# A hybrid decoder step on one core: the RWKV output projection cut into three token ranges, two of them placed among the last tile's steps

### What is the reference?

```python
proj = rms_norm(x) @ w_in                       # q, k, v, RWKV columns, gates g_att and g_rwkv
o_att = merge_groups(outs, lses)                # three head groups, weighted by their softmax denominators -> 256 wide
y_att = o_att @ w_attn_out                      # 256 -> 1024
o_rwkv, ... = rwkv7_time_mix(...)               # per-token recurrence, group norm, bonus, gate -> 512 wide
y_rwkv = o_rwkv @ w_rwkv_out                    # 512 -> 1024
merged = sigmoid(g_att) * y_att + sigmoid(g_rwkv) * y_rwkv
x = x + merged @ w_o
```

### What was edited?

The RWKV projection's input is no longer loaded whole behind the last tile. Pieces of token ranges 0 and 1 (tokens 0 to 687) need only tiles 0 to 5, so their input is loaded by SyncE while tile 7 runs, and split inside tile 7's steps. Range 2 gets tiles up to 6 and the samples by a load, and tile 7's part is written by `finished(NT - 1)` straight into the same SBUF buffer `or2`. The 24 pieces run in the order `RO_ORDER`: first ranges 0 and 1 of the first three blocks, then range 2 of these, then the rest block by block. Pieces 0 to 4 stand among the last attention unit's steps, pieces 5 to 11 behind them, and the other 12 are shared out over the nine merge turns (`IN_TURN` on TensorE, `OUT_TURN` on VectorE). The pieces use six banks in turn (`O_BANKS`) and the turned merges banks 0 and 1. The gates have a ring of three buffers; the first three blocks and all merge inputs are loaded by SyncE. The first `w_o` piece waits for `mlo` block by block instead of for all eight. Two counting semaphores (`n_scaled`, `n_eps`) are folded into others with the counts moved up, which changes no order.

```diff
+O_BANKS = (2, 3, 4, 7, 6, 5)
+RO_ORDER = ((0, 0), (0, 1), (1, 0), (1, 1), (2, 0), (2, 1), (0, 2), (1, 2), (2, 2), (3, 0), (3, 1), (3, 2)) + \
+    tuple((r, c) for r in range(4, 8) for c in range(3))
+RO_ENDS = tuple(max(j for j, (r, c) in enumerate(RO_ORDER) if r // 2 == n) + 1 for n in range(4))
+GATE_ENDS = tuple(RO_ORDER.index((r, 2)) + 1 for r in range(8)) + tuple(24 + 3 * r + 3 for r in range(8))
+IN_TURN = (1, 1, 2, 1, 2, 1, 2, 1, 1)
+OUT_TURN = (2, 1, 2, 1, 2, 2, 2, 2, 1)
 BL = 32
...
-            weights(B_RO // 2 + 1, first)
+            weights(B_RO // 2 + 1, B_RO // 2 + 2)
+            sp.wait_ge(sem("z_stored"), 16 * 16)
+            sp.wait_ge(sem("mm_att"), 16)
+            sp.wait_ge(sem("o_free"), 16 * 7)
+            for n in range(2):
+                sp.dma_start(orl[:, n].bitcast(F32), orwT[:, :, n * PC:(n + 1) * PC]).then_inc(sem("or_loaded"), 16)
+            for n in range(2):
+                sp.dma_start(gring[n][:], gT_v[n + KD]).then_inc(sem(f"gate_loaded{n}"), 16)
+
+            def load_attended(g):
+                sp.dma_start(mo[:, :, g], ao[g, 0:S].rearrange("(t p) c -> p t c", p=P)).then_inc(sem("mo_loaded"), 16)
+
+            sp.wait_ge(sem("o_free"), 16 * 8)
+            sp.dma_start(or2[:, :, 0:7 * P - 2 * PC], orwT[:, :, 2 * PC:7 * P]).then_inc(sem("or2_loaded"), 16)
+            sp.dma_start(or2[:, :, S - 2 * PC:PC], orwT[:, :, S:T]).then_inc(sem("or2_loaded"), 16)
+            sp.wait_ge(sem("a_max"), 18)
+            sp.wait_ge(sem("pe_tile"), step("mm_y", NT - 1))
+            load_attended(0)
+            load_attended(1)
+            sp.wait_ge(sem("mm_att"), 24)
+            sp.dma_start(gring[2][:], gT_v[2 + KD]).then_inc(sem("gate_loaded2"), 16)
+            for s in range(2):
+                sp.wait_ge(sem(f"ao_stored{s}"), 256)
+            load_attended(2)
+            sp.dma_start(mo9[:, 0], ao[:, S:T].rearrange("g p c -> p g c")).then_inc(sem("mo_loaded"), 16)
+            weights(B_RO // 2 + 2, first)
 
...
+                if i == NT - 1:
+                    act.wait_ge(sem("or_loaded"), 32)
+                    for n in range(2):
+                        nc.scalar.activation(orh[:, n], orl[:, n].bitcast(F32), ACT.Copy).then_inc(sem("or_hi"), 1)
...
+            squared(NT - 1)
             attend(weighed, NT, 0)
-            squared(NT - 1)
             attend(store, NT - 1, 2)
             deviation(NT - 1)
             attend(turned_weights, NT, 0)
+            act.wait_ge(sem("or2_loaded"), 32)
+            act.wait_ge(sem("dve_tail"), step("o_ready", NT - 1))
+            nc.scalar.activation(orh2[:], or2[:], ACT.Copy).then_inc(sem("or_hi"), 1)
             attend(store, NT, 0)
...
+                act.wait_ge(sem("gated"), GATE_ENDS[n - 3])
+                act.dma_start(gring[n % 3][:], gT_v[(n + KD) % N_GA]).then_inc(sem(f"gate_loaded{n % 3}"), 16)
+
+            def residual(k):
+                act.dma_start(stage[:, k % 2], xT_c[k]).then_inc(sem(f"res_loaded{k % 2}"), 16)
+
+            for n in range(3, 6):
+                load_gate(n)
...
+                if i == NT - 1:
+                    for n in range(2):
+                        dve.wait_ge(sem("or_hi"), n + 1)
+                        TT_(orl[:, n], orl[:, n].bitcast(F32), orh[:, n].bitcast(F32), ALU.subtract).then_inc(sem("or_lo"), 1)
...
+            def gated(j):
+                n, c = RO_ORDER[j] if j < 24 else (KD + (j - 24) // 3, j % 3)
+                dve.wait_ge(sem(f"gate_loaded{n % 3}"), 16 * (n // 3 + 1))
+                dve.wait_ge(sem("mm_piece"), P_RO + j + 1)
+                piece = ym[:, n % KD, c * PC:(c + 1) * PC]
+                gate, out = gring[n % 3][:, c * PC:(c + 1) * PC], bank[O_BANKS[j % 6]][:, 0:PC]
+                if j < 24:
+                    TT_(piece, out, gate, ALU.mult).then_inc(sem("gated"), 1)
+                    dve.wait_ge(sem("gated"), j + 1)
+                    dve.sem_inc(sem(f"bank_free{j % 2}"), 1)
+                else:
+                    TT_(gate, out, gate, ALU.mult).then_inc(sem(f"bank_free{j % 2}"), 1)
+                    dve.wait_ge(sem(f"bank_free{j % 2}"), (P_RO + j) // 2 + 1)
+                    TT_(piece, piece, gate, ALU.add).then_inc(sem("gated"), 1)
...
+            for j in range(9):
+                gated(j)
+            dve.wait_ge(sem("wkvp_stored"), 32)
+            dve.wait_ge(sem("mo_loaded"), 16 * (G + 1))
             weights(0, mo9, md9, mn9, [NS, 1, G, H])
-            dve.wait_ge(sem("mo_loaded"), 16 * G)
             weights(1, mo, md, mn, [P, NT, G, H])
+            j = 9
             for t in range(9):
-                if t < KD:
-                    gated(t)
                 merge(t)
+                for j in range(j, j + OUT_TURN[t]):
+                    gated(j)
+                j += 1
                 if t:
                     attention_low(t - 1)
             attention_low(8)
-            for n in range(KD, N_GA):
-                gated(n)
-                if n > KD:
-                    merged_low(n - 1 - KD)
...
+            def out_piece(j):
+                if j >= 6:
+                    pe.wait_ge(sem(f"bank_free{j % 2}"), (P_RO + j - 6) // 2 + 1)
+                out, chunk, c = bank[O_BANKS[j % 6]][:, 0:PC], (j - 24) // 3, j % 3
+                if j < 24:
+                    chunk, c = RO_ORDER[j]
+                    pe.wait_ge(sem("or_lo"), c + 1)
+                    hi, lo = (orh2, orl2) if c == 2 else (orh[:, c], orl[:, c])
+                    operand = lambda b, k: (hi, lo)[b][:, k]
+                else:
+                    operand = lambda b, k: (oah, oal)[b][:, k, c * PC:(c + 1) * PC]
+                base, kk = (B_RO, 4) if j < 24 else (B_AO, 2)
+                n, o = chunk // (KD // kk), chunk % (KD // kk)
+                pe.wait_ge(sem("w_split"), base + n + 1)
+                for k in range(kk):
+                    for a, b in parts:
+                        last = pe.matmul(out, wpart[a][:, n % 2, o * kk + k], operand(b, k),
+                                         start=(k == 0 and (a, b) == (0, 0)), stop=(k == kk - 1 and a == 1))
+                last.then_inc(sem("mm_piece"), 1)
...
+            pe.wait_ge(sem("act_tile"), step("u_ready", NT - 1))
+            pe.wait_ge(sem("mm_gq_out"), 4 * NT)
+            pe.wait_ge(sem("dve_tile"), step("s_sum", NT - 1))
+            out_piece(0)
+            out_piece(1)
             variance(NT - 1)
+            out_piece(2)
             attend(turned_weights, NT, 0)
+            out_piece(3)
             attend(attended, NT, 0)
-
...
+            out_piece(4)
+            pe.wait_ge(sem("act_tile"), step("y_dev", NT - 1))
+            for j in range(5, 12):
+                out_piece(j)
...
-                    narrow(B_RO, 4, t + 1, orh, orl)
+                for j in range(j, j + IN_TURN[t]):
+                    out_piece(j)
+                j += 1
...
+            for j in range(24, 48):
+                out_piece(j)
...
+                    rows_piece(r % 2, n, bank[q % 2], (mhi, mlo), None if q else "m_lo")
```

More of the change, by code:

```diff
@@ L694, in _ @@
             pool.wait_ge(sem("qz_ready"), 16 * G)
-            ends = [P_RO + 6 * (n + 1) for n in range(N_RO)] + [P_AO + 12 * (n + 1) for n in range(N_AO)]
+            ends = [P_RO + RO_ENDS[n] for n in range(N_RO)] + [P_AO + 12 * (n + 1) for n in range(N_AO)]
             for n in range(2, N_AO + N_RO + 2):
@@ L1748, in _ @@
             attend(attended, NT, 0)
[L1749 to L1752 removed]
+            dve.wait_ge(sem("or_hi"), 3)
+            TT_(orl2[:], or2[:], orh2[:].bitcast(F32), ALU.subtract).then_inc(sem("or_lo"), 1)
             def weights(n, m, d, x, shape):
@@ L1814, in _ @@
             attention_low(8)
-            for n in range(KD, N_GA):
-                gated(n)
-                if n > KD:
-                    merged_low(n - 1 - KD)
+            for n in range(KD):
+                for c in range(3):
+                    gated(24 + 3 * n + c)
+                if n:
+                    merged_low(n - 1)
             merged_low(KD - 1)
```

199 lines of the change are left out of this document (80 added, 119 removed).

### Where does the old version spend its time?

One profiled execution on the slowest core, in us unless ns is written; L12 is line 12 of the kernel. 1 busy time (PEld: TensorE's weight loads), 2 busy tenths in 40 slices (PEclk: granted clock), 3 DMA queues, 4 the chain that ended last, 5 costly groups with the idle time before them and its releaser, 6 DMA issues.

```text
span 2034.2 us, 31361 instructions
## 1 busy us (share of the span) xinstructions
PE 1892.1 (93%) x12463; PEld 1809.2 (89%) x12463; DVE 1060.9 (52%) x1286; ACT 478.1 (24%) x830; POOL 510.9 (25%) x318
## 2 busy tenths in 40 slices
PE   5999999999998989999937789999999999999998
PEld 5999998777898978888837689999999999999998
DVE  5978316777377756666635756545444545410000
ACT  4221234334130133333421122222222122200000
POOL 2222222222223420010001223232323232333332
PEclk9999999999998998999978899999999999999999
DMA  4221222334773673534232334323332322184221
GB/s 166 83 83 73 84 68 82 129 129 157 231 158 117 189 219 90 137 84 126 73 110 101 125 117 168 109 104 124 114 124 104 111 96 87 64 338 135 73 93 47
DMA packets 170928, 245.26 MB, mean 121 GB/s; under 512 B 59568, under 2 KB 127328, under 8 KB 169824
## 3 DMA queue, kind: packets, MB, share of 16 engines
q1 hardware_dynamic: 118344, 143.67, 22.7%
q10 hardware_dynamic: 52488, 100.22, 14.3%
HBM read 173.52 MB, written 89.13 MB: 129 GB/s over the span
## 4 chain that ended last, share of the span: by engine, by line
PE 78%; DVE 12%; issue 4%; DMA 3%; ACT 2%; SPq 0%; ACTq 0%; DVEq 0%
PE bank L1951 46%; PE bank L2470 12%; PE bank L2034 4%; PE bank L2196 3%; PE bank L2056 2%; PE bank L2398 2%; PE bank L2213 2%; DVE gq L1543 1%; PE bank L2228 1%; PE bank L1971 1%; PE bank L2293 1%; DMA srow<-svec 1%; PE bank L2245 1%; PE bank L2167 1%; DVE nsum L1285 1%
## 5 line engine op out<-in xcount | busy, mean ns | idle before, releaser
L1951 PE MATMUL bank<-ahi,whi 128*128 128x344 f32 x1776 | 577.9, 325 | 5.3 <-ACT stage L948 3.5
L1951 PE MATMUL bank<-ahi,wlo 128*128 128x344 f32 x1776 | 569.1, 320 | 0.0
L1951 PE MATMUL bank<-alo,whi 128*128 128x344 f32 x1776 | 568.6, 320 | 0.0
L648 POOL TENSOR_SCALAR whi<-wraw 128x1024 fp32r<-128x1024 f32 x130 | 154.9, 1192 | 1207.8 <-PE bank L1951 828.5
L1951 PEld LDWEIGHTS bank<-ahi,whi 128*128 128x128 f32 x1776 | 335.6, 189 | 16.8 <-issue 9.6
L1951 PEld LDWEIGHTS bank<-alo,whi 128*128 128x128 f32 x1776 | 335.2, 189 | 2.4 <-issue 2.3
L1951 PEld LDWEIGHTS bank<-ahi,wlo 128*128 128x128 f32 x1776 | 335.2, 189 | 0.0
L650 POOL TENSOR_TENSOR wlo<-wraw,whi 128x1024 fp32r<-128x1024 f32 x130 | 322.6, 2482 | 10.8
L1876 DVE TENSOR_TENSOR ug<-bank,nrs 128x344 f32<-128x344 f32 x132 | 67.9, 515 | 231.0 <-PE bank L1951 230.1
L2470 PE MATMUL bank<-hhi,whi 128*128 128x344 f32 x528 | 168.2, 320 | 1.7 <-DVE yst L1933 1.1
L2470 PE MATMUL bank<-hhi,wlo 128*128 128x344 f32 x528 | 168.0, 319 | 0.0
(11 more groups left out here) (328 smaller groups left out, 3194.3 us busy)
## 6 DMA issues: line engine op xcount, KB each, us to landing
wraw<-in_wst SPq DMA_DIRECT2D x136, 512.0 KB, 3.5
hloT<-hlo_st ACTq DMA_DIRECT2D x22, 516.0 KB, 2.7
hlo<-hloT ACTq DMA_DIRECT2D x22, 516.0 KB, 10.7
gT<-stage ACTq DMA_DIRECT2D x16, 516.0 KB, 4.0
stage<-gT ACTq DMA_DIRECT2D x16, 516.0 KB, 3.3
nq<-nqs SPq DMA_DIRECT2D x16, 512.0 KB, 3.4
nq<-nq SPq DMA_DIRECT2D x16, 512.0 KB, 4.6
out_qkT<-stage ACTq DMA_DIRECT2D x12, 516.0 KB, 3.0
```

The lines of the kernel that those rows point to most:

```text
L648: nc.gpsimd.tensor_scalar(whi[:, s], wraw[:, s], 1.0, 0.0, ALU.mult, ALU.add).then_inc(sem("w_hi"), 1)
L1951: last = pe.matmul(out[:, 0:PC], wpart[a][:, s, k], by[b][:, k, n * PC:(n + 1) * PC], start=(k == 0 and (a, b) == (0, 0)), stop=(k == KD - ...
```

### How long did it take before?

| | |
|---|---|
| median of 3 runs | 2034.19 us (2028.12 to 2034.85) |
| the profiled execution | 2036.0 us, its span 2034.2 us |
| granted TensorE clock, mean | 0.974 |
| TensorE matmul busy | 1892.1 us (93%) |
| VectorE busy | 1060.9 us (52%) |
| ScalarE busy | 478.1 us (24%) |
| GpSimd busy | 510.9 us (25%) |

### What happened to the run time?

The kernel now needs 2.3% less time.

The changed kernel takes 1985.92 us (median of 4 runs, 1981.49 to 1991.39) against 2031.44 for the kernel before (median of 4, 2028.12 to 2034.85). The ratio is 0.9765, its 95% interval 0.9742 to 0.9789, so 43 to 52 us less. The forecast was 46.9 less: 1987 from the runs shown then.

A forecast was written before the change was run, and what follows sets the result against it. Bound by 30 us of TensorE idle before the first piece, then TensorE and VectorE alternating through two banks, then VectorE. Savings of 42, 1.5 and 3.4 sum to 46.9: 2034.19 becomes 1987, range 1978 to 2001.

The forecast's parts named there:

- Tile 7: Last tile: ScalarE's two input copies make `gv` 0.5 us late; VectorE's two subtractions, 3.2, fit its idle time.
- Up to the merge weights: From y at 1045.2 to 1057, when group 2's load, issued at 1050.1, has landed and releases the merge weights.
- The ninth gated piece: VectorE, ahead of the merge weights: pieces 6 to 8 gated by about 1055.5, before the merge loads land.
- ScalarE's stores: Behind y: the last unit's stores, 1.1 us, issued after ScalarE's range 2 copy, to 1047.7.
- The late-input rival: Merge inputs: group 2's load lands late, so the turns begin 4 to 7 us later, 1991 to 1994; 12 in 100.
- Merge weights: Ahead of the turns: 4 us instead of 5.4, bounds 2.9 and 5.4, since ScalarE has nothing queued there; to 1061.
- The split behind piece 8: GpSimd's weight block split beside gated pieces and a wait: priced at nothing; even 2.5 us would end ahead of 1057.
- The turns: Nine merge turns: VectorE decides, 30.6 us plus 7.5 for three GpSimd splits, 38.1, to 1099; TensorE needs 25.5.
- The 1 us for the last turn's way: End of the nine turns: about 1 us for the last turn's way through TensorE and ScalarE.
- The attention projection: From 1099.3 to 1139.3: 40.0 us instead of 41.5, with VectorE's first wait 1.2 instead of 2.25.
- The rival of the half clock: TensorE stays at half clock among many short waits, pieces of 12 cost 3.6 us: 2006; 7 in 100.
- `w_o`: Behind the last `mlo`: three matmuls of the first piece instead of 24, partly offset by the half clock; 3.4 us saved.

The follow-up runs named there:

- three_a_turn: Changed kernel without early pieces: three ahead of the turns, three in each of the first seven, merge weights right behind the loads; 1994.53 us, ratio 0.9805.
- loads_late: Changed kernel with the merge loads of groups 0 and 1 issued only with group 2's, behind the last unit's stores; 1989.96 us, ratio 0.9772.
- three_two: three_a_turn, with each piece also waiting until the piece two before it has been evicted; 2008.79 us, ratio 0.9856.
- two_ahead: Changed kernel, but from piece 6 on each piece waits for the eviction of the piece two before it, not six; 1991.91 us, ratio 0.9793.
- wo_waits: Changed kernel, but all 24 matmuls of w_o's first piece wait for the last low part, as before the change; 1991.30 us, ratio 0.9785.
- split_after: Changed kernel, but GpSimd's low part of three weight blocks waits for the merge beside it; 1982.40 us, ratio 0.9737.
- after: The changed kernel itself, as traced in its profile; median 1985.92 us, ratio 0.9765 against the kernel before.
- split_fill: split_after with 18, 13 and 4 matmuls whose results nobody reads ahead of the last three waits of w_o's first piece; 1979.20 us, ratio 0.9717.

### Why was the prediction right, step by step?

**Tile 7**: forecast 0.5, measured nothing. ScalarE's copies (two in 2.58) fill the idle 2.19 ahead of `gv`, which now follows without a gap, 0.2 late against the y of tile 5. The last y is not late at all: from tile 5's y to it are 54.71 us before and 54.65 after. VectorE's subtractions take 3.08 (3.2 forecast), and the scores behind them still wait 1.10 for TensorE:

```profile
1009.95 2.58 ACT L1093 ACTIVATE orh<-orl 128x1376 fp32r<-128x1376 f32 x2
1012.42 0.59 ACT L1095 ACTIVATE gv<-bank 128x512 f32<-128x512 f32 x1
```
```profile
1013.61 3.08 DVE L1673 TENSOR_TENSOR orl<-orl,orh 128x1376 fp32r<-128x1376 f32 x2
1017.79 0.69 DVE L1612 SCALAR_TENSOR_TENSOR sc<-bank,cst 128x512 f32<-128x512 f32 x1 [1.10 <-PE bank L2240]
```

**Up to the merge weights**: forecast 11.8 behind y (1057 against 1045.2), released by a DMA; measured 10.4, released by TensorE's ninth piece. So the path was the wrong one of the two that were priced. The ninth gated piece was forecast 10.3 behind y (1055.5) and ended 10.2 behind it; the loads were priced too long, in two steps. ScalarE's stores were priced behind its copy, but went out at 1039.98, 0.3 into a copy of 1.35, so group 2's load was issued 3.1 behind y and not 4.9. And it landed sooner: in three_a_turn, where no piece stands ahead of the weights, the wait for the DMA ends 5.9 behind the issue (6.9 forecast) and 9.8 behind y. The late-input rival (1991 to 1994) is 0.6 us away from being the bound, and loads_late shows what later loads cost, 4.6 at the last `mlo`.

**Merge weights**: forecast 4, measured 4.65. In the three kernels where the weights begin later or without early pieces (loads_late, three_a_turn, three_two) they take 3.6, so 1.1 is lost here. The step that was wrong is "ScalarE has now nothing queued there". Ahead of its exponentials ScalarE waits for the ninth gated piece to issue the third gate load, and only then loads its table, to 1051.47; the exponential comes at 1051.48. The split behind piece 8 was priced at nothing, and that holds for the time, though not for the reason given. It does hold L1800 (0.80 instead of 0.16), a step that the reasoning, which looked at gated pieces alone, left out. But L1800 would have ended at 1050.38 without it and ended at 1051.02, both ahead of the table load's end, so the hold is covered.

**The turns**: forecast 38.1, measured 36.8. VectorE's three held turns cost 2.75 (1.15 + 2.44 instead of twice 0.42), 1.77 (2.72 instead of 0.95) and 2.9 (1.29 + 2.45 instead of twice 0.42), 7.4 against 7.5 forecast. A gated piece takes 0.51 and a wait of 0.15 to 0.23 for its own end, with pieces behind each other every 0.74, not 0.65 as forecast. The 1 us for the last turn's way was not there: its last gated piece and the low part behind it covered it. (The first of the three splits comes behind the twelfth piece, not the thirteenth as the forecast says; no term hung on that.) VectorE decides, as said: it is busy 91% of the turns, with the low parts gone they take 31.0, and two ahead doesn't lengthen them. The section "SBUF: two separate sides" of the Trainium skill's "SBUF — State Buffer" holds where it was weighed: a gated piece beside a split takes 0.52.

**The attention projection**: forecast 40.0, measured 40.4. Forecast was a first piece at the full clock (wait 1.2); the wait was 2.25, as before, and two of 0.65 followed, since TensorE had stood 4.07 us for the last merge. The rival of the half clock came in part: 0.87 from 1060 to 1098, half level behind the waits of 2.66 and 4.07 us. It cost nothing in most turns, where VectorE is behind (wo_waits stays at the full clock behind the first of these waits, and its turns are 0.2 shorter), and 2.4 here. The cycling through banks that the Trainium skill tells of ("TensorE: Matmul & The Clock Gate", "A second HAM failure mode: psum-queue depth-cycling") did not settle in: between these two waits the clock went back to full (0.157 to a matmul again from 1063 on).

**`w_o`**: forecast 3.4 less, measured 3.6 (9.4 to 5.8), 4.6 by wo_waits. The same code spreads from 5.7 to 6.8 over the traces, with the place at which the half clock begins.

**Sum**: 46.9 forecast, 49.35 in the stage of the two traces, 45.5 between medians, both within the interval of 43 to 52. Tile 7 cost 0.5 less than the sum had it. Behind y the sum was beaten by 1.4 ahead of the weights, 1.3 in the turns and 0.2 in `w_o`, and missed by 0.65 in the weights and 0.4 in AO: 2.4 together. The mechanism is the one forecast: early inputs, early pieces, VectorE as the bound. That the median came within 1.4 us of the forecast is in part luck: the errors of the terms add up to 4.5 and partly cancel, and the four times spread over 10 us.

**Which part of the change gave what.** Along the last `mlo`: 138.0 before; 112.7 with early inputs and merge loads, three gate buffers and the first merge ahead of the gated pieces (three_two), 25.3 less, which no run divides further; 100.9 with six accumulators (three_a_turn), 11.8 less; 92.2 with the early pieces and fewer of them in the turns, 8.6 less. With the early pieces in place six accumulators give 5.4 (two_ahead, 97.7), so the shares depend on the order in which they are taken. Behind the last `mlo` the `w_o` term gives 3.6. The prediction counted the first three together, so it could not say that the accumulators and the early pieces each do much of the other's work.

### What carries over to other kernels?

When two engines alternate through two buffers, more buffers and work moved out of the loop cure the same illness: measure each with the other absent (here 11.8 us) and present (5.4). Price what GpSimd splits beside every VectorE operation of two tile inputs, also those behind the ones you look at, and put it where VectorE reads accumulators. When two waits run side by side, only the one that ends last has a price: look for a table load before blaming the split. A wait on TensorE can cost twice, once itself and once as matmuls at the half clock behind it; work that would be idle filler elsewhere pays if it stands in that wait.

### What did the runs show of the hardware?

ScalarE's DMA issues went out while its own copy ran (1039.98, 0.3 us into 1.35 us). GpSimd's copy of a weight block, with one tile input, holds VectorE too: L1815 took 1.15 instead of 0.42 beside it, and the copy itself took 1.51 beside a merge and 1.05 beside gated pieces. The half clock came behind waits of 2.66, 4.07 and 4.37 us, and behind 1.94 in split_after, not behind 1.53 in after. The length of the wait alone does not decide: behind the same merge TensorE waited 2.66 us in after and 2.65 in wo_waits, and only in after do the matmuls behind it come at the half level:

```profile
1059.36 0.69 PE L2473 MATMUL bank<-cst,om 128*128 128x128 f32 x2 [2.66 <-DVE om L1816]
```
```profile
1065.11 0.44 PE L2473 MATMUL bank<-cst,om 128*128 128x128 f32 x2 [2.65 <-DVE om L1816]
```

A wait of 2.04 went both ways too (full in split_after, half in split_fill). Merge loads of 3 MB took 16.7 us, with gate and weight loads beside them; 1 MB, with the others done before, was in after 5.9 (three_a_turn).
